# One 512-column product for both activation halves in the ups and downs, with the streamed weight parts moved by 64 bytes

## The chip, the cores and the metric

The kernel runs on one core of a Trainium2 chip. The metric is the device time of one execution in microseconds. Three executions of the kernel before took 1475.59, 1476.02 and 1478.04 us, a median of 1476.02 us.

## The reference, cut to what matters

The reference is a transformer of two blocks of two layers each, for one sequence of 256 tokens with 1024 features, all in float32. The parts that the change touches are the feed-forward parts. In the first block, for each of two layers:

```
hn = rmsnorm(h, gains[2])
ff = square(relu(hn @ w_up[layer])) @ w_down[layer]      # 1024 -> 4096 -> 1024
h = h + rmsnorm(ff, gains[3])
h = h + sigmoid(h @ w_ple_gate[layer]) * (p[layer] @ w_ple[layer])
```

In the second block, for each of two layers:

```
xn = _rms_norm(x, ffn_norm[l])
gate = causal_dwconv(xn @ ffn_w_gate[l], conv_w[l], conv_b[l])
x = x + (silu(gate) * (xn @ ffn_w_up[l])) @ ffn_w_down[l]  # 1024 -> 2816 -> 1024
```

Around them stand a gated delta rule with an mLSTM (layer 0 of the first block), a windowed attention (layer 1) and a mixer of five attention kinds (second block), each with a large projection in and one out.

## The kernel before, in words

The whole residual `h` lives in SBUF with features on the partitions: 8 chunks of 128 features, 256 tokens each. Every large product is made in a split form for precision. A float32 operand is kept as two tiles of the type float32r: a high half (the value rounded by a cast) and a low half (the value less its high half). A product of two such pairs is three matmuls, high by high, high by low and low by high, added in PSUM; `tensor_product` (line 518) issues them on lines 520, 521 and 522. Its first argument pair stands in the array (128 columns are loaded for each matmul), the second streams through it.

Weights come by DMA in panels of up to 2048 columns per partition into three raw slots, in the order that `weight_plan` (line 288) writes out. Each panel is split in two parts of up to 1024 columns. For each part ScalarE casts the high half (`scalar_split`, line 709) and VectorE subtracts it from the raw weights for the low half (`vector_split`, line 811). There are four half slots, so the cast of part n waits until TensorE is done with part n - 4. SyncE issues a panel's DMA once VectorE has made the second low half of the panel three before.

The order of work on each engine is written out by hand: `tensor_program`, `scalar_program`, `vector_program` and `gpsimd_program` go through the stages in the same order, and semaphores tie them together. Each engine works its own list strictly in order. PSUM's eight banks are taken in turn (`Banks.fill`); TensorE waits until the last reader of a bank has read it.

The stages that the change touches:

- *Up of the first block* (`tensor_feed_forward_1`, line 1743; `scalar_...`, 1755; `vector_...`, 1818; `gpsimd_...`, 1848). 16 panels of 256 features. The first two are done together (`tensor_two_feature_linear`). For each of the others `tensor_feature_linear` (line 553) makes, for two parts of 128 features, eight products of 256 columns into the two halves of one bank. VectorE then applies max(x, 0) times the norm's factor from the bank into `r` (line 1831), ScalarE squares `r` into the high half of `aT` (line 1765), GpSimd squares `r` into float32 (line 1855), and VectorE subtracts for the low half of `aT` (line 1836). In VectorE's list the two weight splits for a panel two further on stand ahead of these steps.
- *Down of the first block*: four output pairs of 256 features. `tensor_pair_panels` (line 647) goes through 32 chunks in four panels; in each part it makes the products of the first 128 output features and then of the other 128, each half of a bank. VectorE multiplies the finished bank by the gain into `u` (line 871) and ScalarE squares the bank for the norm's sum.
- *Down of the second block, layer 0*: the same with 22 chunks in three panels; VectorE adds the bank to `h` (line 948). Layer 1's down has the tokens on the partitions and streams the weights.

Stages whose result has tokens on the partitions (`by_tokens` panels and the last down) hold the activations in the array and stream up to 512 columns of weights.

`two_views` (line 368) gives the activation pair `hT` two views, one moved by 16 elements (64 bytes): `k.hT` where activations stream and `k.hT_standing` where they stand in the array. In the last layer `aT`, which stands in the array in that stage, is moved by 16 elements too (`before_aT`, line 500).

## Time and profile before

| What | Time |
|---|---|
| Runs of the kernel before | 1475.59, 1476.02, 1478.04 us; median 1476.02 |
| The profiled execution | 1473.24 us |
| Its span in the trace | 1471.9 us |
| Mean granted TensorE clock | 0.992 |

The profile is of one execution. Times are microseconds, those marked ns nanoseconds. PE is TensorE's matmuls, PEld its weight loads, DVE VectorE, ACT ScalarE, POOL GpSimd. L520 is line 520 of the kernel. The ends of matmuls are modelled and overlap, so the distance between the starts of two matmuls, not the duration printed, tells what one takes. Window times are from the span's start.

### The profile page before, as it was taken

To read this page: it belongs to the slowest core of one execution; us is meant where nothing else is said; L and a number is where in the kernel's file an instruction comes from. 1 tells how busy PE (TensorE), PEld (TensorE's weight loads), DVE (VectorE), ACT (ScalarE), POOL (GpSimd) and SP (SyncE) were. 2 spreads that over 40 slices of the span, in tenths; PEclk is the share of its full clock that TensorE was granted. 3 is DMA by queue.
4 is the path that set the end of the run, shared out by engine and by line. 5 is a ranking of instruction groups with operands and counts; after the bars stand their busy time and mean duration, and the time that the engine had idled before them with its cause. 6 is when DMAs were issued, how large, how long until landed. Compare 5 with 4: busy or idle time off the path is not lost.

```text
span 1471.9 us, 25586 instructions
## 1 busy us (share of the span) xinstructions
PE 1432.9 (97%) x10644; PEld 1344.6 (91%) x10644; DVE 977.0 (66%) x1487; ACT 772.8 (53%) x1219; POOL 110.2 (7%) x100
## 2 busy tenths in 40 slices
PE   7999989999999989999999999999999999999999
PEld 7989989999997889999998889999998788999987
DVE  5575677664689766654485756877756665677764
ACT  6744445444475554443376775544445676544442
POOL 0004112100000011100000000011100000011100
PEclk9999999999999989999999999999999999999999
DMA  8532146656463336555644323555565412355563
GB/s 265 168 114 86 59 154 195 196 172 200 144 229 117 114 118 195 180 196 176 198 147 158 101 83 98 187 176 185 177 200 179 142 60 85 121 169 172 184 190 110
DMA packets 180428, 228.17 MB, mean 155 GB/s; under 512 B 5964, under 2 KB 148940, under 8 KB 180312
## 3 DMA queue, kind: packets, MB, share of 16 engines
q1 hardware_dynamic: 179304, 221.75, 47.3%
q0 software_dynamic: 1008, 4.77, 0.9%
q8 instruction: 85, 1.39, 0.4%
q14 instruction: 31, 0.25, 0.0%
HBM read 225.46 MB, written 1.05 MB: 154 GB/s over the span
## 4 chain that ended last, share of the span: by engine, by line
PE 78%; DVE 12%; ACT 7%; issue 2%; POOL 0%; DMA 0%; ACTq 0%; SPq 0%; DVEq 0%; POOLq 0%
PE bank L520 22%; PE bank L522 21%; PE bank L521 21%; DVE weights_low L811 5%; ACT weights_high L709 3%; PE bank L528 2%; PE bank L1031 2%; PE bank L2143 2%; PE bank L2121 2%; DVE cv L3086 1%; ACT S L2220 1%; ACT S L2210 1%; DVE cv L3083 1%; DVE pad L3073 0%; DVE cv L3092 0%
## 5 line engine op out<-in xcount | busy, mean ns | idle before, releaser
L811 DVE TENSOR_TENSOR weights_low<-weights_raw,weights_high 128x1024 fp32r<-128x1024 f32 (+2 forms) x421 | 507.1, 1226 | 273.7 <-ACT weights_high L709 273.4
L709 ACT CAST weights_high<-weights_raw 128x1024 fp32r<-128x1024 f32 (+2 forms) x421 | 425.8, 1034 | 257.7 <-PE bank L522 256.5
L520 PE MATMUL bank<-hT,weights_high 128*128 128x256 f32 x1640 | 468.8, 286 | 12.6 <-DVE weights_low L811 6.4
L522 PE MATMUL bank<-hT,weights_low 128*128 128x256 f32 x1640 | 464.7, 283 | 0.0
L521 PE MATMUL bank<-hT,weights_high 128*128 128x256 f32 x1640 | 460.6, 281 | 0.0
L520 PEld LDWEIGHTS bank<-hT,weights_high 128*128 128x128 f32 x1640 | 310.5, 189 | 19.0 <-issue 13.8
L521 PEld LDWEIGHTS bank<-hT,weights_high 128*128 128x128 f32 x1640 | 312.3, 190 | 0.3
L522 PEld LDWEIGHTS bank<-hT,weights_low 128*128 128x128 f32 x1640 | 310.2, 189 | 0.2
L520 PE MATMUL bank<-aT_high,weights_high 128*128 128x256 f32 x688 | 192.9, 280 | 0.2 <-DVE weights_low L811 0.2
L522 PE MATMUL bank<-aT_high,weights_low 128*128 128x256 f32 x688 | 192.0, 279 | 0.0
L521 PE MATMUL bank<-aT_low,weights_high 128*128 128x256 f32 x688 | 192.0, 279 | 0.0
L520 PEld LDWEIGHTS bank<-aT_high,weights_high 128*128 128x128 f32 x688 | 129.1, 188 | 0.4 <-DVE weights_low L811 0.4
L522 PEld LDWEIGHTS bank<-aT_high,weights_low 128*128 128x128 f32 x688 | 129.3, 188 | 0.0
L521 PEld LDWEIGHTS bank<-aT_low,weights_high 128*128 128x128 f32 x688 | 128.7, 187 | 0.0
L520 PE MATMUL bank<-weights_high,hT 128*128 128x512 f32 (+1 forms) x288 | 115.8, 402 | 0.0
L522 PE MATMUL bank<-weights_high,hT 128*128 128x512 f32 (+1 forms) x288 | 112.5, 391 | 0.0
L521 PE MATMUL bank<-weights_low,hT 128*128 128x512 f32 (+1 forms) x288 | 112.1, 389 | 0.0
L520 PEld LDWEIGHTS bank<-weights_high,hT 128*128 128x128 f32 x288 | 54.7, 190 | 13.2 <-issue 3.3
L522 PEld LDWEIGHTS bank<-weights_high,hT 128*128 128x128 f32 x288 | 54.7, 190 | 11.3
L521 PEld LDWEIGHTS bank<-weights_low,hT 128*128 128x128 f32 x288 | 54.8, 190 | 10.4
L3039 ACT ACTIVATE cv<-cv 128x512 f32<-128x512 f32 x22 | 13.9, 632 | 95.9 <-DVE cv L3086 95.9
L1765 ACT ACTIVATE aT_high<-r 128x512 fp32r<-128x512 f32 x32 | 20.2, 632 | 64.8 <-DVE r L1831 64.8
(434 smaller groups left out, 1985.4 us busy)
## 6 DMA issues: line engine op xcount, KB each, us to landing
weights_raw<-in_w_up SPq DMA_DIRECT2D x32, 1024.0 KB, 5.4
weights_raw<-in_w_down SPq DMA_DIRECT2D x32, 1024.0 KB, 5.1
weights_raw<-in_ffn_w_gate SPq DMA_DIRECT2D x22, 1024.0 KB, 5.3
weights_raw<-in_ffn_w_up SPq DMA_DIRECT2D x22, 1024.0 KB, 5.3
weights_raw<-in_w_in SPq DMA_DIRECT2D x20, 1024.0 KB, 5.0
weights_raw<-in_ffn_w_down SPq DMA_DIRECT2D x18, 1024.0 KB, 5.0
weights_raw<-in_w_in_ab SPq DMA_DIRECT2D x16, 1024.0 KB, 5.6
weights_raw<-in_w_o SPq DMA_DIRECT2D x10, 1024.0 KB, 4.9
```

The costliest lines, as they stand in the source:

```text
L520: k.E.matmul(out, xh, wh, start=first, stop=False)
L521: k.E.matmul(out, xh, wl, start=False, stop=False)
L522: return k.E.matmul(out, xl, wh, start=False, stop=last)
L528: mm = k.E.transpose(bank[0:src.shape[-1], i * P:(i + 1) * P], src, k.ident)
L709: k.A.copy(w.halves(n)[0], w.raw_part(n)).then_inc(*k.s.weight_high(n))
L811: k.V.tensor_tensor(low, w.raw_part(n), high.bitcast(F32), ALU.subtract).then_inc(*k.s.weight_low(n))
L1031: mm = k.E.matmul(bank[:, hd * P:(hd + 1) * P], x(hd), y(hd), start=True, stop=True)
L1765: A.activation(m.aT[0][:, c:c + 2, :].rearrange("p k n -> p (k n)"), m.r[:, i, :], ACT.Square).then_inc(*s.relu_high((st, c)))
L2121: mm = E.matmul(bank[:, x * nk:(x + 1) * nk], m.QK[i][p0:p0 + d, c, t * P:(t + 1) * P], m.QK[i][p0:p0 + d, g.key_block(c), 0:nk], start=no ...
L2143: mm = E.matmul(bank[:, (t * 4 + hh) * 64:(t * 4 + hh + 1) * 64], m.PT[:, b, hh, :], g.values(hh, u), start=(x == 0), stop=(x == len(block ...
L2210: e = A.activation(m.S[:, i, hh, c0:c0 + nk], m.S[:, i, hh, c0:c0 + nk], ACT.Exp, bias=m.mx[:, i, t, hh:hh + 1], accum_out=m.den[:, i, t, ...
L2220: e = A.activation(m.S[:, i, hh, c0:c0 + nk], bank[:, x, :], ACT.Exp, scale=scale, bias=m.mx[:, i, t, hh:hh + 1], accum_out=m.den[:, i, t, ...
```

## The change: what it does

The two halves of the activations are put into one tile (`BothHalves`, `joined`), so that one access pattern reaches chunk c of the high and of the low half. A product in the changed stages is then two matmuls: the high weights stand and both activation halves stream, 512 columns, into a whole bank (high half of the activations into the first 256 columns, low half into the others); the low weights stand and the high activation half streams, 256 columns, into the first half of the bank. Each bank now holds 128 output features instead of 256, and its two halves are added when it is read.

This form is used for the ups of the first block from feature 512 on, for the first three of four output pairs of both of its downs, and for the same three pairs of the second block's down in layer 0. The last pair keeps the old form, as do all other stages.

The reading changes with it. In the ups ScalarE copies the second half of a bank to `sq`, VectorE adds the first half, and after both banks of a panel the rectifying step works from SBUF; ScalarE and GpSimd wait for that step by a new signal. In the downs of the first block ScalarE copies, VectorE adds, ScalarE squares the sum from SBUF and VectorE applies the gain in place. In the second block VectorE adds one half after the other to `h`.

The placement changes. `hT` has only one view, and its halves follow each other directly. Each half slot of the weights has 128 more columns, and a part can start 16 elements into its slot: both halves where the weights stream, the high half alone in the new products, none elsewhere. `before_aT` is gone, and 72 elements ahead of `memT` are new.

```diff
+HALF_SLOT = 1024 + 128
...
-        at = (n % self.n_half) * (self.width // 2)
-        return [x[:, at:at + a * b].rearrange("p (k n) -> p k n", k=a) for x in (self.high, self.low)]
+        at = [(n % self.n_half) * HALF_SLOT + shift for shift in self.plan[j]["shift"]]
+        return [x[:, i:i + a * b].rearrange("p (k n) -> p k n", k=a) for i, x in zip(at, (self.high, self.low))]
...
+STANDING, STREAMED, BOTH_STREAM = (0, 0), (16, 16), (16, 0)
...
+def tensor_product_both(k, bank, x, c, w, first, last):
+    (wh, wl), high = w, x.x[:, 0, c, :]
+    if first:
+        k.E.matmul(per_head(bank[:, :], 2, SEQ), wh, x.x[:, :, c, :], start=True, stop=False)
+        return k.E.matmul(bank[:, 0:SEQ], wl, high, start=False, stop=False)
+    k.E.matmul(bank[:, 0:SEQ], wl, high, start=False, stop=False)
+    return k.E.matmul(per_head(bank[:, :], 2, SEQ), wh, x.x[:, :, c, :], start=False, stop=last)
+
+def tensor_feature_both(k, st, key, xT, c):
+    n = k.w.first_part[k.w.take(key)]
+    for i in range(2):
+        bank = k.banks.fill((st, c, i))
+        k.E.wait_ge(*k.s.weight_low.at(n + i))
+        w = k.w.halves(n + i)
+        for d in range(DC):
+            mm = tensor_product_both(k, bank, xT, d, half(w, np.s_[:, d, :]), d == 0, d == DC - 1)
+        mm.then_inc(*k.s.products(("half", n + i), (st, c, i)))
...
+def scalar_half_copied(k, dst, key):
+    k.A.wait_ge(*k.s.products.at(key))
+    k.A.copy(dst, k.banks[key][:, SEQ:512]).then_inc(*k.s.half_copied(key))
+
+def vector_halves_added(k, dst, half, key):
+    k.V.wait_ge(*k.s.half_copied.at(key))
+    k.V.tensor_tensor(dst, half, k.banks[key][:, 0:SEQ], ALU.add).then_inc(*k.banks.read(key))
...
 def scalar_feed_forward_1(k, layer):
...
-        A.wait_ge(*k.banks.was_read((st, c)))
+        if c >= 4:
+            A.wait_ge(*s.active.at((st, c - 4)))
+            for j in range(2):
+                scalar_half_copied(k, m.sq[:, i, j * SEQ:(j + 1) * SEQ], (st, c, j))
+        A.wait_ge(*rectified(k, st, c))
...
 def vector_feed_forward_1(k, layer):
...
+            for j in range(2):
+                vector_halves_added(k, r[:, j, :], m.sq[:, i, j * SEQ:(j + 1) * SEQ], (st, c, j))
+            V.wait_ge(*k.banks.was_read((st, c, 1)))
+            V.scalar_tensor_tensor(r, r, 0.0, R, ALU.max, ALU.mult).then_inc(*s.relu((st, c)))
...
+def vector_out_added(k, st, p, u, gain):
+    c = 2 * p
+    for b in range(2):
+        vector_halves_added(k, u[:, c + b, :], u[:, c + b, :], (st, "out", p, b))
+    pair = u[:, c:c + 2, :]
+    k.V.wait_ge(*k.s.pair_squares.at(((st, "post"), p)))
+    k.V.tensor_tensor(pair, pair, spread(gain[:, c:c + 2], 2, SEQ), ALU.mult).then_inc(*k.s.out_added((st, p)))
...
 def vector_add_out(k, st, p, both=False):
+    if both:
+        for b in range(2):
+            key, h = (st, "out", p, b), k.h[:, 2 * p + b, :]
+            k.V.wait_ge(*k.s.products.at(key))
+            k.V.tensor_tensor(h, h, k.banks[key][:, 0:SEQ], ALU.add).then_inc(*k.s.step())
+            k.V.wait_ge(*k.s.step.last())
+            k.V.tensor_tensor(h, h, k.banks[key][:, SEQ:512], ALU.add).then_inc(*k.banks.read(key))
+        return
```

## Rows read from the trace of the kernel before

**Rows 1.** The page's busy times: engine, us, share of the span, instructions.
```profile
span 1471.9 us, 25586 instructions
...
PE 1432.9 (97%) x10644; PEld 1344.6 (91%) x10644; DVE 977.0 (66%) x1487; ACT 772.8 (53%) x1219; POOL 110.2 (7%) x100
```

**Rows 2.** The page's chain that ended last: shares by line.
```profile
PE bank L520 22%; PE bank L522 21%; PE bank L521 21%; DVE weights_low L811 5%; ACT weights_high L709 3%; PE bank L528 2%; PE bank L1031 2%; PE bank L2143 2%; PE bank L2121 2%; DVE cv L3086 1%; ACT S L2220 1%; ACT S L2210 1%; DVE cv L3083 1%; DVE pad L3073 0%; DVE cv L3092 0%
```

**Rows 3.** Busy us by stretch: layer 1's up and down, second block's first down.
```profile
565.00:737.00 172.00, 172.00 (x1462) 172.00 (x1463) 97.88 (x103) 73.90 (x82) 19.29 (x17) 1.00 0.59 190
1057.00:1104.00 47.00, 47.00 (x402) 47.00 (x401) 26.62 (x29) 21.82 (x27) 0.00 (x0) 1.00 0.61 202
```

**Rows 4.** TensorE's timeline in a down: start, duration, line, operands, count.
```profile
299.80 0.28 PE L520 MATMUL bank<-aT_high,weights_high 128*128 128x256 f32 x1
...
302.98 0.28 PE L520 MATMUL bank<-aT_high,weights_high 128*128 128x256 f32 x1
```

**Rows 5.** TensorE's timeline, weights streaming 512 columns past hT.
```profile
445.22 0.39 PE L520 MATMUL bank<-weights_high,hT 128*128 128x512 f32 x1
...
451.98 0.40 PE L522 MATMUL bank<-weights_high,hT 128*128 128x512 f32 x1
```

**Rows 6.** TensorE's timeline, weights streaming past the memory tiles.
```profile
460.11 0.39 PE L521 MATMUL bank<-weights_low,memT_high 128*128 128x512 f32 x1
...
462.92 0.40 PE L521 MATMUL bank<-weights_low,memT_high 128*128 128x512 f32 x1
```

**Rows 7.** TensorE's timeline, bT streaming 256 columns.
```profile
177.07 0.28 PE L520 MATMUL bank<-bT_high,weights_high 128*128 128x256 f32 x1
...
179.95 0.28 PE L520 MATMUL bank<-bT_high,weights_high 128*128 128x256 f32 x1
```

**Rows 8.** TensorE's timeline, two neighbouring groups of 128-column matmuls.
```profile
144.06 1.95 PE L1031 MATMUL bank<-scratch,N 128*128 128x128 f32 x16
145.84 1.95 PE L1031 MATMUL bank<-N,scratch 128*128 128x128 f32 x16
```

**Rows 9.** TensorE's groups by line and form: count, busy us, mean ns, idle before.
```profile
L520 PE MATMUL bank<-hT,weights_high 128*128 128x256 f32 x1632 | 466.6, 286 | 12.6 <-DVE weights_low L811 6.4 <-DVE hT L887 4.9 <-DVE hT L891 1.2
...
L520 PE MATMUL bank<-aT_high,weights_high 128*128 128x256 f32 x688 | 192.9, 280 | 0.2 <-DVE weights_low L811 0.2
```

**Rows 10.** VectorE's timeline at the start of layer 1's up.
```profile
565.76 0.68 DVE L1831 SCALAR_TENSOR_TENSOR r<-bank,factor 128x512 f32<-128x512 f32 x1
567.60 0.69 DVE L1836 TENSOR_TENSOR aT_low<-r,aT_high 128x512 fp32r<-128x512 f32 x1 [1.15 <-POOL r L1855]
568.21 2.36 DVE L811 TENSOR_TENSOR weights_low<-weights_raw,weights_high 128x1024 fp32r<-128x1024 f32 x2
570.48 0.68 DVE L1831 SCALAR_TENSOR_TENSOR r<-bank,factor 128x512 f32<-128x512 f32 x1
```

**Rows 11.** GpSimd's timeline in the same stretch.
```profile
566.52 1.04 POOL L1855 TENSOR_TENSOR r<-r 128x512 f32<-128x512 f32 x1 [3.68 <-DVE r L1831]
```

**Rows 12.** ScalarE's timeline in the same stretch.
```profile
571.20 0.63 ACT L1765 ACTIVATE aT_high<-r 128x512 fp32r<-128x512 f32 x1 [2.19 <-DVE r L1831]
571.73 1.99 ACT L709 CAST weights_high<-weights_raw 128x1024 fp32r<-128x1024 f32 x2
```

**Rows 13.** VectorE's timeline ahead of layer 1's up: 256-wide steps.
```profile
540.36 0.42 DVE L920 TENSOR_TENSOR mixed<-mixed,bank 128x256 f32<-128x256 f32 x1 [0.26 <-PE bank L543]
540.82 0.42 DVE L922 TENSOR_TENSOR h<-h,mixed 128x256 f32<-128x256 f32 x1
541.16 0.41 DVE L920 TENSOR_TENSOR mixed<-mixed,bank 128x256 f32<-128x256 f32 x1
```

**Rows 14.** ScalarE's timeline: a 256-wide read of a bank.
```profile
558.74 0.47 ACT L775 ACTIVATE factor<-bank,consts 128x256 f32<-128x256 f32 x1 [1.79 <-PE bank L695]
```

**Rows 15.** TensorE's timeline: its wait for a weight split.
```profile
564.85 0.36 PE L520 MATMUL bank<-hT,weights_high 128*128 128x256 f32 x1 [0.49 <-DVE weights_low L811]
```

More of the change, by code:

```diff
@@ L644, in tensor_deep_panel, with tensor_pair_panels @@
             k.banks.let_go((st, "out", i))
-def tensor_pair_panels(k, st, p, xT, chunks, key, ready):
-    bank = k.banks.fill((st, "out", p))
+def tensor_pair_panels(k, st, p, xT, chunks, key, ready, both=False):
+    banks = [k.banks.fill((st, "out", p, b)) for b in range(2)] if both else [k.banks.fill((st, "out", p))] * 2
     for k0 in range(0, chunks, 8):
@@ L855, in residual_after @@
 def residual_after(k, st, p):
+    if st == ("ff2", 0) and p < 3:
+        return k.banks.was_read((st, "out", p, 1))
     return k.banks.was_read((st, "out", p)) if st[0] in ("m2", "ff2") else k.s.residual.at((st, p))
@@ L1769, in scalar_feed_forward_1 @@
             scalar_split(k, k.w.first(("down", layer, k0, 256 * p)) + 2)
-        scalar_out_squares(k, st, p)
+        if p < 3:
+            for b in range(2):
+                scalar_half_copied(k, m.u[:, 2 * p + b, :], (st, "out", p, b))
+            A.wait_ge(*k.banks.was_read((st, "out", p, 1)))
+            scalar_pair_square(k, (st, "post"), p, m.u[:, 2 * p:2 * p + 2, :].rearrange("p k n -> p (k n)"))
+        else:
+            scalar_out_squares(k, st, p)
         if layer == 0 and p == 1:
```

121 lines of the change are left out of this document (67 added, 54 removed).

## The prediction

> **What bounds the kernel now.** I read the page's busy shares first, then the chain, then stretches of the stages that change, then single matmuls. TensorE is busy for 97% of the span, VectorE for 66% and ScalarE for 53% [rows 1]. The chain of waits gives 22%, 21% and 21% of the span to the three matmuls of one product, lines 520, 521 and 522, and 5% to VectorE's splitting of weights [rows 2]. In the stretches of layer 1's up and down and of the second block's first down TensorE is busy all the time at a granted clock of 1.00, the 2.4 GHz level, while VectorE and ScalarE are busy little more than half of it [rows 3]. So in the changed stages time is what the matmuls take, one start after the other; work on the other engines costs only if it makes TensorE wait.
>
> The duration printed for a matmul (280 ns for 256 columns) overlaps its neighbours and is of no use here; the distance between starts is. From 299.80 to 302.98 lie 27 matmuls of 256 columns: 3.18 / 27 = 117.8 ns each, so a product of three takes 353.3 ns [rows 4]. From 445.22 to 451.98 lie 29 matmuls of 512 columns: 6.76 / 29 = 233.1 ns each [rows 5]. Two of 256 take 235.6. The length goes almost wholly with the columns: the issue of a matmul and its weight load are hidden, and what is fixed for one matmul is at most 235.6 - 233.1 = 2.5 ns.
>
> **The change, part by part.** *Products.* Each changed product goes from three matmuls of 256 columns to one of 512 (high weights on both activation halves) and one of 256: the same 768 columns, one matmul and one weight load fewer. How many: ups, features from 512 on, 14 panels x 2 parts x 8 chunks = 224 per layer, 448 in both; downs, 3 output pairs x 32 chunks x 2 = 192 per layer, 384; the second block's first down, 3 x 22 x 2 = 132. Together 964 of the 1,632 + 688 products of three 256-column matmuls on hT and aT [rows 9]. The trace has no stream in which the two lengths alternate, nor a 512-column operand in two pieces that lie far apart, so I bound it. Nearest rows: 233.1 + 117.8 = 350.9 ns, 2.4 ns less than 353.3. Low end: a 128-column matmul takes 111.3 ns (16 in 1.78 us [rows 8]), which I take as the least for 256 columns, and twice it for 512: 333.9 ns, 19.4 less. High end: the slowest stream of 256 columns, 24 in 2.88 us or 120.0 ns each [rows 7], and twice it for 512: 360.0 ns, 6.7 more. I take the nearest rows: 964 x 2.45 ns = 2.4 us less.
>
> *Placement.* The stream at 120.0 ns differs from that at 117.8 only in where its moving tile begins: worked out from the tile sizes, bT begins 96 bytes past a multiple of 128, hT and aT 64 bytes past one, and the weights at one. So a start can cost 2.2 ns in a matmul of 256. After the change hT, aT and the gate's hT still lie at 64. Where weights stream, weights and stationary activations both lay at 0 and both now lie at 64, so I cost that move at nothing. The memory tiles go from 96 to 64: their 96 matmuls of 512 take 234.2 ns (12 in 2.81 us [rows 6]) against 233.1 elsewhere, 0.1 us less. In the new products the high weights are at 64 like the streamed activations and the low weights at 0. No row shows a 256-column stream with its next load at the same offset: between +2.2 and -2.2 ns per 256 columns, taken as 0.
>
> The Trainium skill has a rule that speaks against all of this (SBUF — State Buffer, "SBUF: two separate sides"): TensorE's ports wait for nobody, wherever a tile lies. By it every placement edit is worth 0 and the alternatives below that rest on placement vanish. The trace disagrees by the 2.2 ns above.
>
> *Ups, evacuation.* A 256-feature panel now fills two banks. ScalarE copies the low half of each, VectorE adds the other half, and the rectifying step reads SBUF. VectorE's loop of one panel before, while it catches up after the stage's start, goes from 565.76 to 570.48: 4.72 us [rows 10], made of the rectifying step, the wait for GpSimd's square of 1.04 us [rows 11], the subtraction and two splits. TensorE takes 16 x 353.3 = 5.65 us for a panel, so VectorE had 0.93 us to spare. New: add, add, rectify. The nearest rows are a 256-wide add of a bank: 0.34 us from one to the next when nothing is waited for (540.82 to 541.16) and 0.46 when the next one waits (540.36 to 540.82) [rows 13]. The loop becomes 4.72 + 0.34 + 0.46 = 5.52 us against TensorE's new 16 x 350.9 = 5.61. It fits by 0.09 us. ScalarE's loop: square to cast 0.53, two casts 1.99 [rows 12], two copies at no more than 0.47 each [rows 14], under 3.5 of 5.61 us, and the copies end before VectorE's two splits (2.27 us) do, so the adds don't wait. If that cover went, each 0.1 us of the loop beyond 5.61 would cost 28 panels x 0.1 = 2.8 us, once the lead (next sentences) is used up. It also limits a gain: below 345 ns per product VectorE sets the pace of the ups. Queued behind the adds on VectorE are the splits, and TensorE waits for those. At the stage's start their lead is short: the first of the two that begin at 568.21 ends by 569.4 [rows 10], and TensorE, which started a panel at 564.85 [rows 15], wants it 5.61 us later, at 570.46. Before, that lead of 1.0 us grew by 0.93 a panel; now it grows by 0.09. It is thin, but it doesn't shrink. A bank is filled again only four panels on (eight banks, two a panel). The next weight DMAs follow the splits by less than a microsecond more and have three raw slots ahead.
>
> TensorE's one stall on a split at the stage's start, 0.49 us in that same row, stands between the first changed panel and the second. It is set by VectorE work that doesn't change, so the first changed panel of each layer gains nothing: 2 x 16 x 2.45 ns = 0.1 us back.
>
> *Downs.* Per output pair ScalarE gets two copies and VectorE two adds and a gain from SBUF, instead of one gain from the bank; in the second block four additions instead of one. At most 4 x 0.46 = 1.8 us, once in 22.6 us (15.5 in the second block), with VectorE busy about 57% [rows 3] and four split halves, 11 us of TensorE work, ahead. Cost 0. The last pair of each stage keeps the old form, so the tails into the norm sums are what they were.
>
> *Sum.* -2.4 - 0.1 + 0.1 = -2.4 us. The profiled execution took 1473.24 us (span 1471.9), the median of the runs is 1476.02, 2.8 us above it. The same difference off the median gives 1473.6 us.
>
> **Rivals.** (a) *A good placement:* loads and stream fall on different places and each 256 columns gain what bT's loses: 3 x 2.2 = 6.6 ns more per product, 9.1 x 516 in downs = 4.7 us, in ups 8.4 allowed by VectorE's 5.52 us loop, x 448 = 3.8: 1467.5 us. For it: placement is seen to matter. Against: no stream of the trace is under 117.8. (b) *A bad placement or a seam in the two-piece operand:* while the 256 stream, the load of high weights reads at the same offset, 64, as the stream. If it costs as bT's, 360.0 ns: 964 x 6.7 = +6.4 us, 1482.4. It is slower as soon as a product passes 353.3 ns. For it: bT; against: the 512 streams have both at one offset and run at 233.1. (c) *VectorE becomes the bound in the ups,* if a 256-wide add takes as long as a 512-wide operation, 0.69 [rows 10]: loop 6.1 us, 28 x 0.45 = +12.6, less the lead of 1.0 in each layer and 516 x 2.45 ns = 1.3 in downs: +9.3, 1485.3. It decides from 0.2 us more in the loop. Against: the 0.42 us adds. (d) *Columns alone count,* nothing fixed is saved: 1476.0. For it: 117.8 and 233.1 are both near 0.46 ns a column. (e) *A weight load is paid in full:* the product would lose one, 111.3 ns [rows 8], 107 us in all, 1369; against it, 117.8 ns holds 256 columns and a load of 128, which alone paces at 111.3, so they overlap.
>
> The Trainium skill (TensorE: Matmul & The Clock Gate, "The mechanism" of Part 3) says that a load runs beside a matmul only in other row groups; that is case (e), as all loads here use all rows. The trace disagrees with it by the sum in (e).
>
> **How the numbers follow.** Forecast 0.46; (a) 0.24; (b) 0.15; (c) 0.05; (d) 0.09; (e) 0.01. 0.2% is 2.95 us, about the least that can be told from no change, and my 2.4 lies just inside. Of the forecast's own spread (1471.5 to 1475.5) I give 0.17 to faster and 0.29 to the same. Faster: 0.17 + 0.24 + 0.01 = 0.42. Same: 0.29 + 0.09 = 0.38. Slower: 0.20. Range: low end of the product with the ups held at 5.52 us is 516 x 19.4 ns = 10.0, plus 28 x 0.13 = 3.7: 1462.3; I go to 1464. High: (b), 1482; (c) stays out.
>
> **What would show it.** Right: starts of the pair 351 ns apart, TensorE without a gap in ups and downs, VectorE's loop in the ups 5.5 to 5.6 us, 964 matmuls fewer. (a) or (b): the pair under 347 or over 354 ns. (c): TensorE waiting on weights_low in the ups. It would be wrong in mechanism if the memory or token stages moved by more than 0.3 us, or if the 512-column matmul with two pieces paced far from 233.

## The result and the profile after

The changed kernel takes 1460.26 us, median of 5 runs (1458.26 to 1468.47), against 1475.59 us for the kernel before on the same chip (5 runs, 1473.51 to 1478.04): a ratio of 0.9906, 95% interval 0.9885 to 0.9928. It is 15.3 us faster. I had said 1473.6 us, with a range from 1464 to 1482.

The page of the changed kernel, its span, busy times and chain of waits; these answer to [rows 1, 2]:

```profile
span 1463.9 us, 23862 instructions
...
PE 1421.7 (97%) x9680; PEld 1296.6 (89%) x9680; DVE 1005.0 (69%) x1564; ACT 788.4 (54%) x1287; POOL 110.3 (8%) x100
...
PE bank L530 14%; PE bank L542 13%; PE bank L531 13%; PE bank L532 13%; PE bank L541 7%; DVE weights_low L847 6%; ACT weights_high L745 3%; PE bank L560 3%; PE bank L2235 2%; PE bank L1087 2%; PE bank L2213 2%; DVE cv L3178 2%; PE bank L539 1%; ACT S L2312 1%; DVE cv L3175 1%
```

964 matmuls fewer, as counted, and TensorE is still what bounds it. Lines 530 to 532 are the old product of three; 539 and 542 are the 512-column matmul of the new one and 540 and 541 its 256-column one.

The busy time by stretch for the same two windows as in [rows 3] (columns: window, length, busy us and count of TensorE, its loads, VectorE, ScalarE, GpSimd, granted clock, DMA share, GB/s):

```profile
565.00:737.00 172.00, 170.49 (x1083) 153.14 (x1082) 114.93 (x143) 83.38 (x119) 18.16 (x16) 1.00 0.57 188
1057.00:1104.00 47.00, 47.00 (x302) 42.25 (x301) 28.43 (x37) 22.22 (x27) 0.00 (x0) 1.00 0.64 208
```

TensorE has no gap to speak of (the 1.5 us lie after the last down, which now ends inside the window), and the granted clock is 1.00, the 2.4 GHz level, as before. So the gain is in the distance from one matmul to the next. TensorE's timeline in layer 1's down, the new pair (start, duration, line, operands):

```profile
692.23 0.28 PE L541 MATMUL bank<-aT,weights_low 128*128 128x256 f32 x1
692.34 0.40 PE L542 MATMUL bank<-aT,weights_high 128*128 128x512 f32 x1
...
695.70 0.28 PE L541 MATMUL bank<-aT,weights_low 128*128 128x256 f32 x1
```

Ten pairs lie between the first and the last row: 3.47 / 10 = 347 ns, of which 233 for the 512 columns and 113 for the 256. In the ups, one whole panel of 16 pairs:

```profile
600.33 0.39 PE L539 MATMUL bank<-hT,weights_high 128*128 128x512 f32 x1
...
605.88 0.39 PE L539 MATMUL bank<-hT,weights_high 128*128 128x512 f32 x1
```

That is 5.55 / 16 = 347 ns. The pace isn't the same throughout: through most of the first output pair of each of the first block's two downs a product takes 351 ns, after that 347. But two streams that the new products don't touch are faster too. The last output pair of the down, in the old form (24 matmuls), and the tokens with 512 columns (30 matmuls), which answer to [rows 4, 5]:

```profile
703.28 0.28 PE L530 MATMUL bank<-aT,weights_high 128*128 128x256 f32 x1
...
706.00 0.28 PE L530 MATMUL bank<-aT,weights_high 128*128 128x256 f32 x1
```

```profile
444.98 0.39 PE L530 MATMUL bank<-weights_high,hT 128*128 128x512 f32 x1
...
451.78 0.39 PE L530 MATMUL bank<-weights_high,hT 128*128 128x512 f32 x1
```

2.72 / 24 = 113.3 ns against 117.8 in [rows 4], and 6.80 / 30 = 226.7 ns against 233.1 in [rows 5].

The paces below, for this kernel and for the experiments, are means over all distances from one start to the next inside a stream, waits left out, taken from the whole trace. The account against the kernel before:

| stream | before, ns | after, ns | how many | us |
|---|---|---|---|---|
| product in ups (hT) | 353.3 | 346.5 | 448 | 3.0 |
| product in downs (aT) | 353.3 | 348.1 | 516 | 2.7 |
| last output pairs, 256 on aT | 117.8 | 113.3 | 516 | 2.3 |
| other 256 on hT | 117.7 | 116.8 | 3552 | 3.2 |
| tokens, 512 beside hT | 233.0 | 227.8 | 768 | 4.0 |
| last down, 512 beside aT | 232.4 | 227.0 | 264 | 1.4 |
| memory, 512 | 234.0 | 228.7 | 96 | 0.5 |

Together 17.1 us, of which only 5.7 are in the products that were rewritten. The two profiled executions differ by less, 8.0 us of span. Part of that is the granted clock: in 842 to 879 us it averages 0.87 in the changed kernel's trace and 1.00 in the other's; within it, it fell to 0.50, the 1.2 GHz level, after ten microseconds in which TensorE was busy 9.11 us. Stretches of the changed kernel's trace, then the one of the kernel before:

```profile
842.00:879.00 37.00, 34.33 (x227) 30.06 (x228) 20.09 (x42) 22.86 (x69) 0.00 (x0) 0.87 0.17 58
...
846.00:850.00 4.00, 4.00 (x14) 3.35 (x12) 2.16 (x4) 3.71 (x17) 0.00 (x0) 0.50 0.00 0
...
836.00:846.00 10.00, 9.11 (x68) 7.88 (x67) 4.74 (x9) 7.82 (x23) 0.00 (x0) 0.97 0.32 107
```

```profile
842.00:879.00 37.00, 35.55 (x273) 31.68 (x271) 23.54 (x49) 24.04 (x76) 0.00 (x0) 1.00 0.26 86
```

0.13 x 37 = 4.8 us at full speed are missing there; that execution took 1465.16 us, 4.9 above its kernel's median. A little more is missing up to 884 us, where 842 to 884 us averages 0.84 (6.7 us). Near 1200 us it is the other way round: 1196 to 1212 us averages 0.89 in the changed kernel and 0.79 in the one before, 1.6 us back. TensorE is without work for 42.2 us in all against 39.0. So 6.7 - 1.6 + 3.2 = 8.3 us, added to the 8.0, leave under 1 us of the 17.1 unexplained.

### The profile page after: what moved, and what is told of

It reads as the page before. It is cut to its first block, busy times and chain, and to the rows that moved or that the text cites. A ratio compares the mean times of both kernels' runs of the same rounds, so it can differ in the third digit from the quotient of the medians.

```text
span 1463.9 us, 23862 instructions
## 1 busy us (share of the span) xinstructions
PE 1421.7 (97%) x9680; PEld 1296.6 (89%) x9680; DVE 1005.0 (69%) x1564; ACT 788.4 (54%) x1287; POOL 110.3 (8%) x100
## 4 chain that ended last, share of the span: by engine, by line
PE 76%; DVE 14%; ACT 7%; issue 3%; POOL 0%; DMA 0%; ACTq 0%; SPq 0%; DVEq 0%; POOLq 0%
PE bank L530 14%; PE bank L542 13%; PE bank L531 13%; PE bank L532 13%; PE bank L541 7%; DVE weights_low L847 6%; ACT weights_high L745 3%; PE bank L560 3%; PE bank L2235 2%; PE bank L1087 2%; PE bank L2213 2%; DVE cv L3178 2%; PE bank L539 1%; ACT S L2312 1%; DVE cv L3175 1%
## 5 line engine op out<-in xcount | busy, mean ns | idle before, releaser
L530 PE MATMUL bank<-hT,weights_high 128*128 128x256 f32 (+1 forms) x1192 | 340.7, 286 | 13.2 <-DVE weights_low L847 6.3
L531 PE MATMUL bank<-hT,weights_high 128*128 128x256 f32 (+1 forms) x1192 | 335.3, 281 | 0.0
L532 PE MATMUL bank<-hT,weights_low 128*128 128x256 f32 (+1 forms) x1192 | 335.2, 281 | 0.0
L530 PEld LDWEIGHTS bank<-hT,weights_high 128*128 128x128 f32 (+1 forms) x1192 | 226.6, 190 | 19.6 <-issue 13.5
L531 PEld LDWEIGHTS bank<-hT,weights_high 128*128 128x128 f32 (+1 forms) x1192 | 226.4, 190 | 0.2
L532 PEld LDWEIGHTS bank<-hT,weights_low 128*128 128x128 f32 (+1 forms) x1192 | 226.4, 190 | 0.2
L542 PE MATMUL bank<-aT,weights_high 128*128 128x512 f32 x498 | 174.2, 396 | 0.0
L541 PE MATMUL bank<-aT,weights_low 128*128 128x256 f32 x498 | 138.8, 279 | 0.3 <-DVE weights_low L847 0.3
L542 PE MATMUL bank<-hT,weights_high 128*128 128x512 f32 x392 | 138.3, 395 | 0.0
L541 PE MATMUL bank<-hT,weights_low 128*128 128x256 f32 x392 | 109.0, 278 | 0.0
L542 PEld LDWEIGHTS bank<-hT,weights_high 128*128 128x128 f32 x392 | 73.6, 188 | 14.6
L541 PEld LDWEIGHTS bank<-hT,weights_low 128*128 128x128 f32 x392 | 73.5, 188 | 2.4
```

The lines of the kernel that those rows point to most:

```text
L530: k.E.matmul(out, xh, wh, start=first, stop=False)
L531: k.E.matmul(out, xh, wl, start=False, stop=False)
L532: return k.E.matmul(out, xl, wh, start=False, stop=last)
L541: k.E.matmul(bank[:, 0:SEQ], wl, high, start=False, stop=False)
L542: return k.E.matmul(per_head(bank[:, :], 2, SEQ), wh, x.x[:, :, c, :], start=False, stop=last)
```

## The experiments

The question that the account puts: is it the place of the tiles or the products, and which place? In all that follows an offset is where a tile begins within 256 bytes of a partition's memory, worked out from the order and size of the allocations. Within 128 bytes, as I had counted, hT, aT and the gate's hT "still lie at 64". Within 256 bytes the tiles of the streamed stages do move: before, hT's view for standing use began at 0 (high) and 128 (low) and streamed weights at 128; after, both are at 192. Where activations stream they are at 192 (low half of hT before: 64), with standing weights at 128, and at 192 for the new products' high weights. In the last down, aT stood at 0 before with both halves, and is at 192 after. Each ratio below compares a kernel with runs of the kernel before beside it; medians of different kernels come in part from different chips. Each pace comes from one execution, the profiled one.

**The place alone**, with the products of before:

```diff
+HALF_SLOT = 1024 + 128
...
-        at = (n % self.n_half) * (self.width // 2)
+        at = (n % self.n_half) * HALF_SLOT + self.plan[j].get("shift", 0)
...
-    return [panel(key, w, k, 4, n, min(512, n1 - n)) for n in range(n0, n1, 512) for k in (0, 4)]
+    return [panel(key, w, k, 4, n, min(512, n1 - n), shift=16) for n in range(n0, n1, 512) for k in (0, 4)]
...
-HALF_HT = DC * SEQ + 32
+HALF_HT = DC * SEQ
...
-    return [tuple(view(i, shift) for i in range(2)) for shift in (0, 16)]
+    return [tuple(view(i, shift) for i in range(2)) for shift in (0, 0)]
...
+            right("before_memT", 72)
...
-        if l == 1:
-            cut("before_aT", 16)
```

> The kernel before with the changed kernel's placement alone: half slots of 1152 columns, streamed weight parts moved by 16 elements, hT with one view and its halves 8192 bytes apart, the 72 elements ahead of memT, no before_aT. All products are the old three matmuls of 256 columns where activations stream. Theory P (placement sets the pace of the streams where activations stand): the 512-column streams fall from 233.3 to 226.7 ns, as in the changed kernel, and bring 256 x 3 x 6.6 ns = 5.1 us, memory 0.6, last down 1.4: 7.1 us, 0.995 of before. Theory L (placement also makes the 113.3 ns of the last output pair): the 256-column streams of the downs run at 113.3 too, 688 x 3 x 4.5 ns = 9.3 us more, ratio 0.989. Rival to L, theory S (a stream keeps the rhythm that the stream before it left, and the pair of 256 and 512 leaves a good one): downs stay at 117.8. Theory N (the new products bring it all, placement nothing): ratio 1.000, tokens 233.

Measured 1466.49 us (12 runs, 1459.38 to 1476.40), ratio 0.9941 [0.9921, 0.9962]. Tokens 227.9, last down 227.1, memory 228.7 ns: the 6 us of these streams are the place's alone. The 256-column streams on aT were mixed. Layer 0's down and layer 1's, the same code on tiles at the same offsets, 24 matmuls each:

```profile
299.76 0.28 PE L522 MATMUL bank<-aT_high,weights_high 128*128 128x256 f32 x1
...
302.59 0.28 PE L522 MATMUL bank<-aT_high,weights_high 128*128 128x256 f32 x1
...
702.74 0.28 PE L524 MATMUL bank<-aT_high,weights_low 128*128 128x256 f32 x1
...
705.46 0.28 PE L524 MATMUL bank<-aT_high,weights_low 128*128 128x256 f32 x1
```

117.9 ns in the one, 113.3 in the other. So this stream has two paces for one placement (aT even lies at the same address in both downs), and stays in the one it is in for tens of microseconds. Theory P holds. The 113.3 of theory L came in one down of three; the second block's first down was at 117.8 too.

**The products alone**, in the placement of before (hT in two views and the words ahead of aT as there):

```diff
-HALF_SLOT = 1024 + 128
+HALF_SLOT = 1024
...
-STANDING, STREAMED, BOTH_STREAM = (0, 0), (16, 16), (16, 0)
+STANDING, STREAMED, BOTH_STREAM = (0, 0), (0, 0), (0, 0)
...
+HALF_HT = DC * SEQ + 32
```

> The changed kernel's products and reading in the placement of before: half slots of 1024 columns, no shifts of weights, hT in two views with halves 8320 bytes apart, before_aT, no 72 elements ahead of memT. Theory P: streams of 512 columns with standing activations stay at 233.3, and what is saved is the pair's share alone. If the pair owes its 346.7 ns to the form, 964 x 6.6 = 6.4 us, and with theory S the last output pair at 113.3 ns brings 172 x 13.4 ns = 2.3 more: 8.7 us, ratio 0.994. If the pair needs the moved high weights it runs at 351 or above and the gain is 2.4 us or less, 0.998. Theory N: 0.990.

Measured 1476.29 us, ratio 0.9992 [0.9978, 1.0007]. The pair paces at 353.4 ns on hT and at 351.0 on aT in the mean, where some stretches take 349 and others 353; here are ten of the slower:

```profile
692.04 0.28 PE L546 MATMUL bank<-aT,weights_low 128*128 128x256 f32 x1
...
695.57 0.28 PE L546 MATMUL bank<-aT,weights_low 128*128 128x256 f32 x1
```

One matmul and one load fewer bring nothing that can be measured in this placement: the columns are what counts.

**The high weights of the pair back at 128:**

```diff
-STANDING, STREAMED, BOTH_STREAM = (0, 0), (16, 16), (16, 0)
+STANDING, STREAMED, BOTH_STREAM = (0, 0), (16, 16), (0, 0)
```

> The changed kernel with one edit: the high weights of the new products are not moved by 16 elements, so high and low weights both begin at a multiple of 128 bytes. If that shift matters, the pair goes from 346.7 ns to 351 or more: at least +4.1 us on the changed kernel, ratio to before 0.993 or more. If it doesn't, 0.990 and the pair at 346.7.

Measured 1468.73 us, ratio 0.9960 [0.9942, 0.9978]. Pair 350.0 and 353.1 ns, and the last output pairs, whose own tiles didn't move, go back from 113.3 to 117.8. So the 64 bytes of the high weights are worth 1468.7 - 1460.3 = 8.4 us by the medians (8.0 by the ratios), or by the paces 448 x 3.5 + 516 x 5.0 + 516 x 4.5 ns = 6.5 us. The last term belongs to the move only as far as those pairs keep to one pace, and later runs show that they don't always.

**The streams of 512 made to lie with what stands**, in the kernel before. The wider `HALF_HT` also moves the low half of hT from 64 to 192 where it streams:

```diff
-HALF_HT = DC * SEQ + 32
+HALF_HT = DC * SEQ + 64
...
-    return [tuple(view(i, shift) for i in range(2)) for shift in (0, 16)]
+    return [tuple(view(i, shift) for i in range(2)) for shift in (0, 48)]
...
-            cut("before_aT", 16)
+            cut("before_aT", 48)
```

> The kernel before with three numbers changed: HALF_HT from 2048 + 32 to 2048 + 64, the standing view moved by 48 instead of 16 elements, before_aT 48 instead of 16. By the tile sizes both halves of the standing activations then begin at the same offset within 256 bytes as the streamed weights; before, the high half was 128 bytes off. Theory P256 (the offset within 256 bytes is what counts): the 512-column streams on hT go from 233.3 to 226.7 ns and those on aT of the last down from 232.5 to about 227: 5.1 + 1.4 = 6.5 us, ratio 0.9956. Rival (only the offset within 128 bytes counts, and something else of the new placement made the difference): 233.3 and 1.000.

Measured 1468.34 us, ratio 0.9952 [0.9932, 0.9972]: three numbers bring 7 us. Tokens 228.2, last down 226.9, while the memory tiles, which weren't moved, stay at 234.0. Not all of the 7 us comes from the streams of 512: by the paces they give 768 x 4.8 + 264 x 5.5 ns = 5.1 us, and the 256-column streams on hT, at 117.2 ns in place of 117.7, give 4896 x 0.5 ns = 2.4 us.

**The streamed weights back at 128, 64 bytes from what stands**, in the changed kernel (one run):

```diff
-STANDING, STREAMED, BOTH_STREAM = (0, 0), (16, 16), (16, 0)
+STANDING, STREAMED, BOTH_STREAM = (0, 0), (0, 0), (16, 0)
```

> The changed kernel with the weights that stream (tokens, memory, last down) back at 128, so that stream and standing activations lie 64 bytes apart, not 0. Theory A: 233 ns for 512 columns in place of 227.8, in 729 + 261 + 88 matmuls, 5.6 us more, about 1466. Rival C (only 128 bytes apart costs, as in the kernel before): 227.8 stays, 1460.

Measured 1468.03 us; 233.3 ns in all three streams, over 30 matmuls:

```profile
445.00 0.39 PE L530 MATMUL bank<-weights_high,hT 128*128 128x512 f32 x1
...
452.00 0.39 PE L530 MATMUL bank<-weights_high,hT 128*128 128x512 f32 x1
```

Where 512 columns stream, then, of the distances tried only the same offset within 256 bytes is fast: 226.7 at 0 apart (at 128 as at 192), 233.3 at 64, 233.0 in the mixed 0 and 128 of hT before, 232.4 at 128 (both halves of aT before), 234.0 at 96.

I took this for a rule of all streams ("theory A") and tried it where 256 columns stream. **The old products with the high weights shifted**, an edit of the kernel with the place alone:

```diff
-        at = (n % self.n_half) * HALF_SLOT + self.plan[j].get("shift", 0)
+        at = [(n % self.n_half) * HALF_SLOT + shift for shift in self.plan[j].get("shift", (0, 0))]
...
+STANDING, STREAMED, BOTH_STREAM = (0, 0), (16, 16), (16, 0)
```

> The three products of before, everywhere, but every tile where the changed kernel has it, the high weights of ups and downs 64 bytes on as well. Theory A (a matmul is short when the weights loaded beside it lie at the same offset within 256 bytes as what streams): in each product two of the three loads are of high weights, now at 192 like the stream, one of low weights at 128, so 2 x 113.3 + 117.8 = 344.4 ns, as short as the changed kernel's pair of 346.5; total 1459 to 1461 us, and the 512-column form is worth nothing. Rival B (the two-product form is what uses the shift): the streams of 256 stay at 117.3 (hT) and 116.1 (aT) as in the kernel with the placement alone, 1466.5 us.

Measured 1467.03 us, ratio 0.9952 [0.9934, 0.9971], 117.1 ns on hT and on aT: no 344. Theory A falls here; in this placement the form of the products does decide.

**The low weights shifted too:**

```diff
-STANDING, STREAMED, BOTH_STREAM = (0, 0), (16, 16), (16, 0)
+STANDING, STREAMED, BOTH_STREAM = (0, 0), (16, 16), (16, 16)
```

> The changed kernel with the low weights of ups and downs 64 bytes on like the high ones. Theory A: while the 512 columns stream, the load beside them is now at the same offset too, so the pair goes from 346.7 (113.3 + 233.3) to 113.3 + 226.7 = 340.0 ns; 964 x 6.6 = 6.4 us less, 1454 us, and VectorE's loop then sets the pace of the ups at the earliest (up to 2 us of it lost, 1456). Rival B (a rhythm that a stream falls into, whatever the offsets): pair 346 to 350 ns, 1460 us or more.

Measured 1466.65 us, ratio 0.9953 [0.9932, 0.9974]; pair 349.8 and 353.1 ns, slower.

**Every half of the weights shifted:**

```diff
-STANDING, STREAMED, BOTH_STREAM = (0, 0), (16, 16), (16, 0)
+STANDING, STREAMED, BOTH_STREAM = (16, 16), (16, 16), (16, 16)
```

> The changed kernel with every half of the weights 64 bytes on, in all stages. Theory A: what the low half brings in ups and downs (6.4 us), and all other 256-column streams on hT and the gate's activations go from 117.0 and 117.8 to 113.3 ns: 3,430 x 3.7 + 378 x 4.5 = 14.4 us; together 1460.3 - 20.8 = 1439.5 us. Where activations stand beside 512 streamed columns nothing changes. Rival B (rhythm, whatever the offsets): 117 to 118 ns there, within 3 us of 1460.

Measured 1471.21 us, ratio 0.9979 [0.9963, 0.9995]. The gate's stream, 24 matmuls from row to row, first in this kernel, then in the changed one:

```profile
404.77 0.28 PE L531 MATMUL bank<-gate_hT_low,weights_high 128*128 128x256 f32 x1
...
407.65 0.28 PE L531 MATMUL bank<-gate_hT_low,weights_high 128*128 128x256 f32 x1
```

```profile
404.77 0.28 PE L530 MATMUL bank<-gate_hT_high,weights_high 128*128 128x256 f32 x1
...
407.59 0.28 PE L530 MATMUL bank<-gate_hT_high,weights_high 128*128 128x256 f32 x1
```

120.0 ns against 117.5 here, and about 119.9 in the mean on all hT and on aT. A stream of 256 wants the opposite of a stream of 512: at the same offset it is as slow as at any distance tried. I then went over other distances, without a theory that I trusted.

**The shift on the low half only:**

```diff
-STANDING, STREAMED, BOTH_STREAM = (0, 0), (16, 16), (16, 0)
+STANDING, STREAMED, BOTH_STREAM = (0, 0), (16, 16), (0, 16)
```

> The changed kernel with the shift on the low weights in place of the high ones: high at 128, low at 192, stream at 192. It fills the square with the changed kernel (high shifted: pair 346.5 on hT, 348.1 on aT), none shifted (350.0, 353.1) and both shifted (349.8, 353.1). Theory D (the halves have to lie apart from each other, either way): pair 346 to 348, 1460 us. Theory E (the high half has to lie with the stream and the low half away from it): pair 350 to 356, last pairs of the downs at 117.8, 1468 to 1474 us.

Measured 1459.48 us, ratio 0.9891 [0.9870, 0.9911]. Pair 340.5 ns on aT and 343.2 on hT, faster than any other. Ten of them:

```profile
691.87 0.28 PE L541 MATMUL bank<-aT,weights_low 128*128 128x256 f32 x1
691.99 0.39 PE L542 MATMUL bank<-aT,weights_high 128*128 128x512 f32 x1
...
695.27 0.28 PE L541 MATMUL bank<-aT,weights_low 128*128 128x256 f32 x1
```

Neither of the two theories had it below 346. Read with the streams of one length it fits: the low half is loaded beside the 512 columns and lies with them (226.7), the high half is loaded beside the 256 and lies 64 from them (113.3), 340.0 in sum. The last output pairs went back to 117.8, which takes back 2.3 us of the 5.4 that the pair gains, and hT's other streams went from 116.8 to 117.4, 2.1 us more. On hT the 343.2 isn't the place's own pace: a panel of the ups takes 5.51 us there, which is VectorE's loop, where 16 x 340 ns would be 5.44.

**Standing weights 128 bytes from the stream:**

```diff
-STANDING, STREAMED, BOTH_STREAM = (0, 0), (16, 16), (16, 0)
+STANDING, STREAMED, BOTH_STREAM = (48, 48), (16, 16), (16, 48)
```

> The changed kernel with the standing weights at 64 within 256 bytes, 128 from the streamed activations at 192 (so far 64 apart: 117.8 or 113.3 ns; 0 apart: 119.8); in the pair only the low half moves so, the high one stays with the stream. No run has 128 apart in these stages. Theory F (every distance but 0 that is a multiple of 64 does alike): 117 ns on hT, 117.8 on the gate, pair 346 to 348, 1460 us. Rival G (farther is better): 113.3 throughout, 3,430 x 3.7 + 378 x 4.5 = 14.4 us less, 1446 us. Rival H (128 apart costs, as it did in the token stages): 119.8 ns, 3,430 x 2.8 + 0.8 = 10 us more, 1471 us.

Measured 1467.59 us, ratio 0.9944 [0.9925, 0.9963]: 118.7 ns on hT, 119.9 on the gate, nearest to rival H; pair 347.5 and 346.9.

**Standing weights 64 bytes past the stream:**

```diff
-STANDING, STREAMED, BOTH_STREAM = (0, 0), (16, 16), (16, 0)
+STANDING, STREAMED, BOTH_STREAM = (32, 32), (16, 16), (16, 32)
```

> The changed kernel with the standing weights 64 bytes past the streamed activations (at 0) where they were 64 before them; low weights of the pair likewise, high ones with the stream. Theory F (distance alone, whichever side): as the changed kernel, hT 117, gate 117.8, pair 346 to 348, 1460 us. Rival (the side counts): some of these move by more than 1 ns; at 119.8 for all of the old products 1471 us, at 113.3 1446 us.

Measured 1457.47 us, ratio 0.9882 [0.9863, 0.9901]. Here hT goes to 114.9 and the gate to 113.7, in the gate's stream over 24:

```profile
402.82 0.28 PE L532 MATMUL bank<-gate_hT_high,weights_low 128*128 128x256 f32 x1
...
405.54 0.28 PE L532 MATMUL bank<-gate_hT_high,weights_low 128*128 128x256 f32 x1
```

The side counts for these two, but not for everything: the last output pairs went from 113.3 back to 117.8, and the pair stayed at 346.7. And 114.9 is a mean of two paces. In stretches of twelve matmuls, hT's streams of 256 ran at 113.3 in 163 of 238 here and at 117.8 in the others. In the changed kernel it is 48 of 239, in the kernel before none of some 350, and none with the weights at the stream's own offset or 128 bytes from it. So a placement changes how often a stream takes the short pace, and the pace is one of the same two on either side.

**One more VectorE instruction in each changed panel of the ups:**

```diff
             V.wait_ge(*k.banks.was_read((st, c, 1)))
+            V.tensor_scalar(r, r, 0.0, None, ALU.max).then_inc(*s.step())
+            V.wait_ge(*s.step.last())
             V.scalar_tensor_tensor(r, r, 0.0, R, ALU.max, ALU.mult).then_inc(*s.relu((st, c)))
```

> The changed kernel with one more VectorE instruction in each changed panel of the ups (the maximum with 0 taken once more, 512 wide, which changes no value), at 0.69 us by the like operations. VectorE's loop of a panel is 5.51 us in the changed kernel, TensorE's 16 x 346.5 = 5.54. Theory V (the thin lead of the prediction: VectorE is at its limit in the ups): loop 6.2 us, so 28 x 0.66 = 18.5 us less about 1 us of lead in each layer: 1476 to 1479 us, TensorE waiting for the low weights in the ups. Rival W (VectorE has time to spare that its back-to-back trace hides): under 2 us more, 1462 us.

Measured 1472.38 us, ratio 0.9993 [0.9970, 1.0015]. VectorE's timeline of one loop in the changed kernel, then in this one, and one of TensorE's ten waits for the low weights in this up:

```profile
592.28 2.35 DVE L847 TENSOR_TENSOR weights_low<-weights_raw,weights_high 128x1024 fp32r<-128x1024 f32 x2
594.55 0.74 DVE L1893 TENSOR_TENSOR r<-r,bank 128x256 f32<-128x256 f32 x2
595.33 0.69 DVE L1921 SCALAR_TENSOR_TENSOR r<-r,factor 128x512 f32<-128x512 f32 x1
597.18 0.69 DVE L1925 TENSOR_TENSOR aT<-r,aT 128x512 fp32r<-128x512 f32 x1 [1.15 <-POOL r L1947]
597.79 2.35 DVE L847 TENSOR_TENSOR weights_low<-weights_raw,weights_high 128x1024 fp32r<-128x1024 f32 x2
```

```profile
594.46 2.35 DVE L847 TENSOR_TENSOR weights_low<-weights_raw,weights_high 128x1024 fp32r<-128x1024 f32 x2
596.73 0.74 DVE L1893 TENSOR_TENSOR r<-r,bank 128x256 f32<-128x256 f32 x2
597.50 0.43 DVE L1921 TENSOR_SCALAR r<-r 128x512 f32<-128x512 f32 x1
597.97 0.69 DVE L1923 SCALAR_TENSOR_TENSOR r<-r,factor 128x512 f32<-128x512 f32 x1
599.81 0.69 DVE L1927 TENSOR_TENSOR aT<-r,aT 128x512 fp32r<-128x512 f32 x1 [1.16 <-POOL r L1949]
600.42 2.35 DVE L847 TENSOR_TENSOR weights_low<-weights_raw,weights_high 128x1024 fp32r<-128x1024 f32 x2
```

```profile
601.79 0.47 PE L539 MATMUL bank<-hT,weights_high 128*128 128x512 f32 x1 [0.15 <-DVE weights_low L847]
```

The loop goes from 5.51 to 5.96 us, the instruction costing 0.45 where I had put 0.69, and the kernel takes 12 us more. That this equals 28 x (5.96 - 5.54) = 11.8 is luck. In the traces the new products of an up last 82.3 us against 78.5, 3.8 more in each layer and 7.6 in both: the first four panels run as in the changed kernel, using up the lead, and from the sixth on each takes VectorE's 5.96 to 5.97 us. The rest of the 12 us lies elsewhere. The last output pairs of layer 0's down, for one, ran at 117.8 here and those of the other downs at 113.3, though no tile had moved. VectorE is at its limit in the ups, as theory V had it.

What was still open was whether the stages' gains add up, whether the side counts in the pair, and what the form is worth in a good place. **Standing weights and the pair's high half 64 past the stream, its low half with the stream:**

```diff
-STANDING, STREAMED, BOTH_STREAM = (0, 0), (16, 16), (16, 0)
+STANDING, STREAMED, BOTH_STREAM = (32, 32), (16, 16), (32, 16)
```

> The changed kernel with the standing weights 64 bytes past the activations that stream, high halves of the pair too, low halves of the pair with the stream. Theory J (in the pair what counts is: low half with the 512-column stream, high half 64 bytes from it on whichever side; the other stages add their own gain): pair 340 to 341 ns in the downs, ups held at 5.51 us a panel by VectorE, gate at 113.7, hT at 115.2 as in the kernel with the standing weights 64 beyond: 1457.5 - 516 x 6.4 ns (3.3) - 448 x 3 ns (1.3) = 1452.9 us. Rival K (the side counts in the pair: only 64 before it paces at 340): pair 346 or more, 1457 us or more.

Measured 1456.99 us, ratio 0.9880 [0.9857, 0.9903]; pair 348.9 and 349.9 ns. Rival K: of the places tried for the pair only the high half 64 bytes before the stream, with the low half at the stream's offset, gives 340, and my reading of it as a sum of two streams isn't a rule either, since 64 past is the side where 256 columns alone take the short pace more often.

**The pair's halves as in the low-half experiment, the other standing weights 64 past:**

```diff
-STANDING, STREAMED, BOTH_STREAM = (0, 0), (16, 16), (16, 0)
+STANDING, STREAMED, BOTH_STREAM = (32, 32), (16, 16), (0, 16)
```

> The changed kernel with the pair's halves where the low-half experiment had them (high 64 bytes before the stream, low with it: 340.5 on aT, 343.2 on hT) and all other standing weights 64 bytes past the stream (hT 115.2, gate 113.7). Theory L (stages add up): 1459.5 - 3,430 x 2.0 ns (6.9) - 378 x 2.2 ns (0.8) = 1452 us. Rival B (a stream falls into a rhythm that the place doesn't fix): the paces differ from these by more than 1 ns and the time stays at 1457 to 1460.

Measured 1453.07 us (5 runs, 1451.12 to 1453.96), ratio 0.9856 [0.9833, 0.9879]: the fastest of all, 7 us under the changed kernel, with four numbers changed. Pair 340.5 and 343.2, hT 115.3, gate 113.8: the paces came back as each part had shown them, and the forecast of 1452 held to 1 us.

**The old products, all standing weights 64 past**, an edit of the kernel with the old products and the high weights shifted:

```diff
-STANDING, STREAMED, BOTH_STREAM = (0, 0), (16, 16), (16, 0)
+STANDING, STREAMED, BOTH_STREAM = (32, 32), (16, 16), (32, 32)
```

> The three products of before everywhere, tiles as in the changed kernel, but all standing weights 64 bytes past the activations that stream. Theory M (the form counts for nothing once the place is good): 256 columns at 113.7 to 115.2 ns, so a product of three 341 to 346 ns against the pair's 347: 1455 to 1458 us. Rival N (the form is worth what it was with the changed kernel's places, 6.7 us): 117 ns and more on aT, 1463 to 1467 us.

Measured 1458.88 us, but scattered from 1451.92 to 1467.07 over 6 runs, ratio 0.9902 [0.9871, 0.9932]. In the profiled one all of aT runs at 113.3, a product at 340 (24 matmuls below), and hT at 114.7:

```profile
299.59 0.28 PE L525 MATMUL bank<-aT_high,weights_high 128*128 128x256 f32 x1
...
302.31 0.28 PE L525 MATMUL bank<-aT_high,weights_high 128*128 128x256 f32 x1
```

That run, at 1451.92, is as fast as the best kernel with the new products, and 7 us under its own kernel's median. Whether the slower executions hold 117.8 where this one holds 113.3, no trace shows. By the median the old form in this place is level with the changed kernel (0.9902 and 0.9906) without any of its work on ScalarE and VectorE. Whether the new form is worth something beyond it stays open: 5.8 us lie between the medians of the last two kernels, run on one chip, but their intervals overlap.

Form and place together, as ratios to the kernel before (the intervals reach 0.0015 to 0.003 to either side):

| place | three matmuls | two matmuls |
|---|---|---|
| of before | 1 | 0.9992 |
| streams of 512 placed | 0.9941 | 0.9960 |
| and high weights at 192 | 0.9952 | 0.9906 |
| best tried for the form | 0.9902 | 0.9856 |

## Why the prediction was wrong

The direction held, and so did the costs of the work on the other engines. What failed is the place, which I had at zero. Alone it gave 0.9941 and the products alone 0.9992; both together gave 0.9906, so what the products gained they gained only in the new place.

- **The failed step** is "both now lie at 64, so I cost that move at nothing". It takes 128 bytes as the period in which places repeat. That came from one difference in the trace, 120.0 for bT against 117.8, at 96 and at 64 bytes; nothing showed that 64 and 192 are alike. Within 256 bytes the move is from 0 and 128 against 128 to 192 against 192. It measured 5.9 us in the token, memory and last-down streams of the trace, and in the run that made this move in the kernel before, without memory, the same streams gave 5.1 of its 7 us (0.9952). Even within 128 bytes "both lay at 0" wasn't true of the projections out: they used hT's other view, 64 bytes from the weights, in 144 of the 768 matmuls.
- **The memory tiles:** I forecast 0.1 us (234.2 to 233.1), by the same step. It was 0.5 (234.0 to 228.7).
- **The pair at 350.9 ns**, as 233.1 + 117.8, was right in neither placement: 351.0 to 353.4 in the old placement and 346.5 to 348.1 in the new one. "One matmul and one weight load fewer", priced at 2.4 us, saved nothing measurable; rival (d), columns alone, describes that part (1476.0 forecast, 1476.29 measured with the products alone). What the pair gained came from "between +2.2 and -2.2 ns per 256 columns, taken as 0": 6.8 and 5.2 ns per 768 columns, against 6.6 by that bound.
- **Rival (a)**, a good placement at 1467.5 us, was right in kind. It reached only for the changed products (8.5 us; they gave 5.7 by the paces) and so stopped 7 us short. My argument against it, that "no stream of the trace is under 117.8", only said that the old placement had no better one.
- **The low end of the range:** my own working gave 1462.3 us, and I stated 1464 without a reason. The 1460.26 lies below both, as neither had a term for the streams that the products don't touch.
- **The Trainium skill's** rule (SBUF — State Buffer, "SBUF: two separate sides") that TensorE's ports wait for nobody doesn't make a placement worth 0, as I had taken it to do: the same 512 columns take 233.3 or 226.7 ns, by 64 bytes. The page speaks of engines waiting for each other, and no run here shows whether these 6.6 ns are such a wait. Using the disagreement to price a placement at all, and then only where the offset within 128 bytes changed, was half a conclusion.
- **The last output pairs and the rest of hT**, 5.5 us by paces, appear in no step. aT and its weights lie as before, 192 against 128; of hT the low half moved from 64 to 192, and the two kernels that moved it with the old products show 117.2 and 117.3 on hT against 117.7. These streams run at either 117.8 or 113.3. In six kernels of the changed form, with that placement unchanged for them, aT's last pairs were at 113.3 (changed, and with streams 64 apart), at 117.8 (high unshifted, low shifted only), or at one in one down and the other in another (low shifted too, longer VectorE loop). So their own place doesn't fix the pace. The kernel with the longer loop moves no tile at all, so timing or what ran before must have a part; how, no run shows, and the cause of these 5.5 us stays open.
- **VectorE in the ups:** forecast 5.52 us a loop, measured 5.51; "it doesn't shrink" held, with TensorE waiting only at the stage's start, 0.57 us where I had carried over 0.49. The longer loop showed how thin the cover is. Against the real 16 x 346.5 = 5.54 us the margin is 0.03.
- **Downs, ScalarE's copies, banks:** cost 0, held. TensorE waits 0.3 us, once, in the second block's first down.
- The text named what would refute it, "if the memory or token stages moved by more than 0.3 us". They moved by 4.5.

## What to carry to other kernels

When TensorE is busy throughout, measure the distance between starts for each kind of stream, and where tiles move, compare the offsets of what stands and what streams within 256 bytes, not within 128 (longer periods weren't tried). Give a move with unknown effect a range from the spread of paces in the trace times all matmuls of the stages it touches, not zero, however the rewritten part comes out. Offsets are cheap to try: a few constants were worth as much here as half of the whole rewrite. And profile more than one execution before explaining a few microseconds by a pace, since a stream can take another pace without any tile having moved.

## What the runs showed of the hardware

All at a granted clock of 1.00, fp32r operands, loads of 128 columns beside each matmul.

| distance of the standing tile from the streamed one, bytes within 256 | 512 columns, ns | 256 columns, ns |
|---|---|---|
| 0 | 226.7 | 119.8 to 120.0 |
| 64 before | not tried | 117.8 or 113.3 |
| 64 past | 233.3 | 113.3 or 117.8 (means: gate 113.7, hT 114.7 to 115.3, aT 113.3 or 117.8) |
| 96 past (memory before) | 234.0 | 118 (bT, pT in the kernel with 128 apart) |
| 96 before (bT, pT) | not tried | 119.8 |
| 32 before (bT, pT, every half shifted) | not tried | 117.2 to 117.6 |
| 32 past (bT, pT, standing weights 64 past hT) | not tried | 118.2 to 118.4 |
| 128 | 232.4 (aT before); 233.0 (hT before: high half 128, low half 0) | 118.6 to 119.9 |

The rows hold paces of streams that ran undisturbed for a panel or more, or means over such streams, each from one execution. In the row for 64 bytes before, the short pace is the rarer on hT: 48 of 239 stretches in the changed kernel, against 163 of 238 with the weights 64 past.

At 2.4 GHz 226.7 ns are 544 cycles and 233.3 are 560, 113.3 are 272, three at 117.8 are 848, the pair's 340.0 and 346.7 are 816 and 832: these are multiples of 16 cycles. Others aren't, such as the pair's mean of 350.0 (840) and the memory tiles' 234.0 (562), so this is an observation and no rule.

A stream can hold either of two paces for the same code and offsets. In the kernel with the place alone one down ran at 117.8 and the next at 113.3, and in the kernel with the longer VectorE loop the last output pairs did the same from layer 0 to layer 1. I don't know what in the chip does this. The runs show the paces, that they depend on the offset and on something beside it, and that a sum of single streams doesn't forecast an alternating one.
